# A hybrid encoder layer on one core: prefix sums by TensorE with the first list in halves, more places for x and the decay table, and the first h split inside the first stage

**Profile.** One profiled execution on the slowest core, in us unless ns is written; L12 is line 12 of the kernel. 1 busy time (PEld: TensorE's weight loads), 2 busy tenths in 40 slices (PEclk: granted clock), 3 DMA queues, 4 the chain that ended last, 5 costly groups with the idle time before them and its releaser, 6 DMA issues.

```text
span 3459.5 us, 47682 instructions
## 1 busy us (share of the span) xinstructions
PE 3112.2 (90%) x16830; PEld 2527.8 (73%) x16830; DVE 1848.5 (53%) x2593; ACT 1350.2 (39%) x1930; POOL 284.4 (8%) x400
## 2 busy tenths in 40 slices
PE   5789999999477799999999998549999999999997
PEld 2377777777222588888788886249999999999996
DVE  7445656565233434335335335466666666666774
ACT  3543333333233323223223224224444444544654
POOL 1100000000100100100001001000000000100021
PEclk9989999999788899999999999769999999999998
DMA  4743333232788523534424426326666666667895
GB/s 160 307 168 100 126 100 125 94 125 97 212 248 269 213 93 127 172 97 141 158 92 163 136 93 212 143 73 213 200 206 213 205 211 201 200 218 245 292 304 183
DMA packets 163661, 599.55 MB, mean 173 GB/s; under 512 B 19006, under 2 KB 19646, under 8 KB 158702
## 3 DMA queue, kind: packets, MB, share of 16 engines
q1 hardware_dynamic: 115968, 406.29, 35.5%
q0 software_dynamic: 47568, 191.59, 17.1%
HBM read 495.04 MB, written 104.86 MB: 173 GB/s over the span
## 4 chain that ended last, share of the span: by engine, by line
PE 74%; DMA 9%; DVE 8%; issue 5%; ACT 3%; POOL 1%; POOLq 0%; SPq 0%; ACTq 0%; DVEq 0%
PE psum L906 23%; PE psum L908 23%; PE psum L907 23%; DMA fft_in<-a_u_scratch 2%; DMA decay<-in_decay_dram 1%; PE psum L1095 1%; ACT w_hi L1279 1%; DMA piece<-br_scratch 1%; PE psum L1242 1%; DMA acc_scratch<-y_t,idx_late 1%; DVE small L1782 1%; ACT prob L1396 1%; DMA z_in<-z_scratch 0%; PE psum L1204 0%; DMA acc_scratch<-y_late,idx_late 0%
## 5 line engine op out<-in xcount | busy, mean ns | idle before, releaser
L1625 DVE TENSOR_TENSOR w_lo<-w_raw,w_hi 128x1024 fp32r<-128x1024 f32 x664 | 811.9, 1224 | 746.7 <-ACT w_hi L1279 729.0
L1279 ACT ACTIVATE w_hi<-w_raw 128x1024 fp32r<-128x1024 f32 x664 | 698.1, 1052 | 365.7 <-PE psum L908 348.7
L906 PE MATMUL psum<-xin_lo,w_hi 128*128 128x256 f32 x2048 | 582.0, 284 | 7.8 <-DVE w_lo L1625 6.2
L906 PE MATMUL psum<-h_lo,w_hi 128*128 128x512 f32 x1408 | 561.8, 399 | 25.8 <-DVE h_lo L1726 15.2
L908 PE MATMUL psum<-xin_hi,w_lo 128*128 128x256 f32 x2048 | 581.3, 284 | 0.0
L907 PE MATMUL psum<-xin_hi,w_hi 128*128 128x256 f32 x2048 | 578.8, 283 | 0.0
L907 PE MATMUL psum<-h_hi,w_hi 128*128 128x512 f32 x1408 | 558.0, 396 | 0.0
L908 PE MATMUL psum<-h_hi,w_lo 128*128 128x512 f32 x1408 | 557.7, 396 | 0.0
L906 PEld LDWEIGHTS psum<-xin_lo,w_hi 128*128 128x128 f32 x2048 | 388.6, 190 | 9.1 <-DVE w_lo L1625 6.4
L907 PEld LDWEIGHTS psum<-xin_hi,w_hi 128*128 128x128 f32 x2048 | 388.5, 190 | 0.6
L908 PEld LDWEIGHTS psum<-xin_hi,w_lo 128*128 128x128 f32 x2048 | 387.4, 189 | 0.0
(11 more groups left out here) (335 smaller groups left out, 4145.7 us busy)
## 6 DMA issues: line engine op xcount, KB each, us to landing
w_raw<-in_moe_blocks_dram SPq DMA_DIRECT2D x380, 512.0 KB, 4.2
w_raw<-in_p_blocks_dram SPq DMA_DIRECT2D x260, 512.0 KB, 3.5
piece<-br_scratch POOLq DMA_DIRECT2D x30, 512.0 KB, 6.2
hT_scratch<-h_stage POOLq DMA_DIRECT2D x5, 2048.0 KB, 13.9
h_raw<-hT_scratch POOLq DMA_DIRECT2D x20, 512.0 KB, 6.2
piece<-hT_scratch POOLq DMA_DIRECT2D x20, 512.0 KB, 9.2
x_in<-in_x_dram POOLq DMA_DIRECT2D x16, 512.0 KB, 5.3
decay<-in_decay_dram POOLq DMA_DIRECT2D x8, 1024.0 KB, 9.7
```

What stands on the lines that cost most here:

```text
L906: pe.matmul(o, a[0], c[1], start=first, stop=False)
L1279: act.activation(b.whi[slot], b.raw[slot], ACT.Copy).then_inc(s.hi_ready, 1)
L1625: dve.tensor_tensor(b.wlo[slot], b.raw[slot], b.whi[slot].bitcast(F32), ALU.subtract).then_inc(s.w_ready, 1)
```

**Old kernel.**

- median of 3 runs: 3460.3 us (3458.4 to 3461.6)
- the profiled execution: 3461.17 us, span 3459.5 us
- mean granted clock of PE: 0.959 of full speed
- busy: PE, DVE, ACT, POOL: 90%, 53%, 39%, 8%
- chain that ended last: PE 74%, DMA 9%, DVE 8%, issue 5%, ACT 3%, POOL 1%
- DMA: 599.55 MB, 173 GB/s over the span

**Task.**

```python
h = rms_norm(x, norm1_g[l])
cols = h @ w_in[l]
a = spatial_gating(...)                      # gMLP
filt = hyena_filters(L, ...)                 # small MLP on positions, times exp(-t * deltas)
hb = hyena_branch(..., filt, ...)            # long convolution, by FFT
c = memory_attention(..., rms_norm(mem, mem_norm_g[l]), w_kv[l])
...
x = x + merged @ w_out[l]
h = rms_norm(x, norm2_g[l])
x = x + expert_choice_moe(h, ...)
return rms_norm(x, final_g)
```

**Modification.** Three groups of edits. **In the first stage** x gets four places and the decay table three; the new ones lie where keys and values are written later. Loads run that much further ahead. The first h chunk is loaded into `h_first` (the place of `ah_stage`) after the last a_h store and split by ACT and DVE ahead of the barrier, and PE no longer waits at the barrier:

```diff
-        if n >= 2:
-            pool.wait_ge(s.xs_ready, n - 1)
+        if n >= 4:
+            pool.wait_ge(s.xs_ready, n - 3)
...
-        if g >= 2:
-            pool.wait_ge(s.kt_ready, 4 * (g - 1))
-        pool.dma_start(b.decay[:, g % 2, :], t["decay"][:, g, :]).then_inc(s.dec[g % 2], 16)
+        if g >= 3:
+            pool.wait_ge(s.kt_ready, 4 * (g - 2))
+        pool.dma_start(b.decay[g % 3], t["decay"][:, g, :]).then_inc(s.dec[g % 3], 16)
     load_x(0)
+    load_decay(0)
     load_x(1)
-    load_decay(0)
     load_decay(1)
+    load_x(2)
+    load_decay(2)
+    load_x(3)
     for n in range(19):
-        if n + 2 < 18:
-            load_x(n + 2)
+        if n + 4 < 18:
+            load_x(n + 4)
...
-            if g + 2 < 8:
-                load_decay(g + 2)
+            if g + 3 < 8:
+                load_decay(g + 3)
...
     pool.wait_ge(s.ah[1], 64)
+    for j in range(4):
+        pool.dma_start(b.h_first[:, j, :], d.hT[0, :, j * BLK:(j + 1) * BLK]).then_inc(s.h_in[j], 16)
...
     pool.drain().then_inc(s.phase_end, 1)
...
-    for j in range(4):
-        pool.dma_start(b.h_raw[:, j, :], d.hT[0, :, j * BLK:(j + 1) * BLK]).then_inc(s.h_in[j], 16)
...
-    pe.wait_ge(s.main_free, m_of[("value", 1)] + 1)
     pe.drain().then_inc(s.phase_end, 1)
-    pe.wait_ge(s.phase_end, 4)
...
         act.activation(b.pair_tmp, m, ACT.Copy).then_inc(s.main_free, 1)
+    for j in range(4):
+        act.wait_ge(s.h_in[j], 16)
+        act.activation(b.h_hi[:, 2 * j:2 * j + 2, :], b.h_first[:, j, :].rearrange("p (k c) -> p k c", k=2), ACT.Copy).then_inc(s.h_hi_done, 1)
     act.drain().then_inc(s.phase_end, 1)
...
+    for j in range(4):
+        dve.wait_ge(s.h_hi_done, pieces.step())
+        if j:
+            dve.wait_ge(s.h_split, j)
+        dve.tensor_tensor(b.h_lo[:, 2 * j:2 * j + 2, :], b.h_first[:, j, :].rearrange("p (k c) -> p k c", k=2),
+                          b.h_hi[:, 2 * j:2 * j + 2, :].bitcast(F32), ALU.subtract).then_inc(s.h_split, 1)
     dve.drain().then_inc(s.phase_end, 1)
```

**In the expert choice** PE sums the totals and accumulates the shifted totals onto the places itself, so the doubling steps of DVE go:

```diff
-    pe.matmul(b.aux[0], b.lower_b, masks, start=True, stop=True).then_inc(s.places_full, 1)
-    pe.matmul(b.aux[1], b.ones_b, masks, start=True, stop=True).then_inc(s.totals_full, 1)
+    for t in range(TILES):
+        mm = pe.matmul(b.aux[1][:, 0:E], b.ones_b, b.masks[:, 0, :, t], start=t == 0, stop=t == TILES - 1)
+    mm.then_inc(s.totals_full, 1)
+    places = b.aux[0].rearrange("p (e t) -> p e t", t=TILES)
+    pe.matmul(b.aux[0], b.lower_b, masks, start=True, stop=False)
+    every = b.masks.rearrange("p m e t -> p (m e) t")
+    for step in range(1, TILES):
+        mm = pe.matmul(places[:, :, step:], b.ones_b, every[:, :, 0:TILES - step], start=False, stop=step == TILES - 1)
+    mm.then_inc(s.places_full, 1)
...
     dve.wait_ge(s.totals_full, 1)
-    done(dve.tensor_copy(b.total, b.aux[1].rearrange("p (e t) -> p e t", t=TILES)))
-    src, bufs = b.total, [b.sum_a, b.sum_b]
-    for n, step in enumerate((1, 2, 4, 8)):
...
+    done(dve.tensor_scalar(b.total, b.aux[1][:, 0:E], seq, None, ALU.subtract))
     dve.wait_ge(s.places_full, 1)
-    done(dve.tensor_tensor(b.above, b.aux[0].rearrange("p (e t) -> p e t", t=TILES), b.sum_a, ALU.add))
...
+    done(dve.tensor_tensor(b.above[:, E:], above[:, E:], b.total.unsqueeze(2).to_broadcast([P, E, TILES]), ALU.add))
+    dve.scalar_tensor_tensor(out=b.above[:, 0:E], in0=above[:, 0:E], scalar=seq, in1=b.masks[:, 0], op0=ALU.subtract, op1=ALU.mult).then_inc(s.place_ready, 1)
+    done(dve.tensor_tensor(b.above[:, E:], b.above[:, E:], b.masks[:, 1], ALU.mult))
```

The first expert's list is made in halves of 128 places, each gathered as soon as it is read, and the quarters of its rows are transposed into two banks by turns:

```diff
-    one_hot(0)
-    read_list(0)
+    hot(slice(0, TILES), slice(0, P)).then_inc(s.onehot_ready, 1)
+    done(hot(slice(0, TILES // 2), slice(P, CAP)))
+    dve.wait_ge(s.list_full, 1)
+    read_rows(0).then_inc(s.idx_ready, 1)
+    hot(slice(TILES // 2, TILES), slice(P, CAP)).then_inc(s.onehot_ready, 1)
+    dve.wait_ge(s.list_full, 2)
+    read_rows(1).then_inc(s.idx_ready, 1)
...
-    pool.wait_ge(s.idx_ready, 1)
-    gather()
+    for h in range(2):
+        pool.wait_ge(s.idx_ready, h + 1)
+        pool.indirect_dma_start(out=b.gathered[:, h], out_offset=None, in_=d.h2,
+                                in_offset=bass.IndirectOffsetOnAxis(ap=b.idx_next[:, h:h + 1], axis=0)).then_inc(s.gathered[h], 16)
...
+        if q >= 2:
+            pe.wait_ge(s.xin_ready, q - 1)
+        for k in range(4):
+            mm = pe.transpose([b.turned, b.aux[0]][q % 2][:, k * P:(k + 1) * P], b.gathered[:, q // 2, (4 * (q % 2) + k) * P:(4 * (q % 2) + k + 1) * P], b.ident)
```

More of the change, by code:

```diff
@@ L192, in layout @@
     b.v_lo = put("v_lo", [2, 512], F32R)
-    after_kv = at[0]
+    after_kv, at[0] = at[0], phase
+    decay_first = put("decay_first", [4 * HYW])
+    x_first = put("x_first", [2, D])
+    assert at[0] == after_kv
     k3_at = at[0]
@@ L196, in layout @@
     k3_end = at[0]
-    b.decay = put("decay", [2, 4 * HYW])
+    decay = put("decay", [2, 4 * HYW])
+    b.decay = [decay[:, 0], decay[:, 1], decay_first]
     b.kt = put("kt", [2, HYW])
+    ah_at = at[0]
     b.ah_stage = put("ah_stage", [2, 4 * HYW])
-    b.x_in = put("x_in", [2, D])
+    after_ah, at[0] = at[0], ah_at
+    b.h_first = put("h_first", [4, BLK])
+    at[0] = after_ah
+    x_in = put("x_in", [2, D])
+    b.x_in = [x_in[:, 0], x_in[:, 1], x_first[:, 0], x_first[:, 1]]
     b.square = put("square", [D])
@@ L323, in layout @@
     b.above = put("above", [2 * E, TILES])
-    b.sum_a = put("sum_a", [2 * E, TILES])
-    b.sum_b = put("sum_b", [2 * E, TILES])
-    b.total = put("total", [2 * E, TILES])
+    b.total = put("total", [E])
     b.rest = put("rest", [E, TILES])
@@ L1073, in tensor_choice, with list_half @@
     masks = b.masks.rearrange("p m e t -> p (m e t)")
[L1074 to L1086 removed]
+    for t in range(TILES):
[7 more added lines that the diff above has]
+    mm.then_inc(s.places_full, 1)
+def tensor_experts(pe, b, s, main, blocks, take_block, product, next_main):
+    def list_half(e, h):
+        for tile in range(TILES):
+            mm = pe.matmul(b.score[:, h * 8:h * 8 + 5], b.onehot[:, tile, h * P:(h + 1) * P],
+                           b.values[:, bass.ds(e, 1), tile, :].rearrange("p o v -> p (o v)"), start=tile == 0, stop=tile == TILES - 1)
+        return mm
+    def make_list(e):
+        pe.wait_ge(s.onehot_ready, e + 2)
+        list_half(e, 0)
+        list_half(e, 1).then_inc(s.list_full, 1)
     def turn(q, e):
@@ L1343, in scalar_program @@
         act.activation(b.pair_tmp, m, ACT.Copy).then_inc(s.main_free, 1)
+    done, main, chunk, pieces, pairs, conv, nb, turned, aux, squares = (Count() for _ in range(10))
+    for j in range(4):
+        act.wait_ge(s.h_in[j], 16)
+        act.activation(b.h_hi[:, 2 * j:2 * j + 2, :], b.h_first[:, j, :].rearrange("p (k c) -> p k c", k=2), ACT.Copy).then_inc(s.h_hi_done, 1)
     act.drain().then_inc(s.phase_end, 1)
     act.wait_ge(s.phase_end, 4)
-    done, main, chunk, pieces, pairs, conv, nb, turned, aux, squares = (Count() for _ in range(10))
     done.n = 8
@@ L1356, in input_hi @@
                        ).then_inc(s.h_hi_done, 1)
-    act.wait_ge(s.block_done, done.value())
-    for j in range(4):
-        input_hi(j)
     with repeat(act, NCH, [(his, 24), (done, 24), (main, 24), (chunk, 1), (pairs, 4), (conv, 12), (nb, 8), (turned, 8), (aux, 12)]):
@@ L1701, in vector_program @@
         dve.tensor_tensor(b.v_lo[:, v, :], b.pair_tmp, b.v_hi[:, v, :].bitcast(F32), ALU.subtract).then_inc(s.pair_done, 1)
+    main, chunk, pieces, score, turned, aux, conv, norm = (Count() for _ in range(8))
+    dve.wait_ge(s.main_full, m_of[("filt", T2 - 1)] + 1)
+    for j in range(4):
[4 more added lines that the diff above has]
+                          b.h_hi[:, 2 * j:2 * j + 2, :].bitcast(F32), ALU.subtract).then_inc(s.h_split, 1)
     dve.drain().then_inc(s.phase_end, 1)
     dve.wait_ge(s.phase_end, 4)
-    main, chunk, pieces, score, turned, aux, conv, norm = (Count() for _ in range(8))
     main.n = m_of[("pad", 0)]
```

107 lines of the change are left out of this document (54 added, 53 removed).

**Effect.** The edit saved 1.1% of the run time.

| kernel | median us | runs | ratio to the kernel before, 95% interval |
|---|---|---|---|
| before | 3460.95 | 4 | |
| after, first set | 3423.66 (3420.69 to 3427.2) | 4 | 0.9886 [0.9874, 0.9898] |
| after, second set, beside 7 runs of before at 3461.3 | 3427.25 (3425.57 to 3430.07) | 4 | 0.9903 [0.9887, 0.992] |

The change is faster by 1.0 to 1.1%: 37.3 us between the medians of the first set, 34.0 in the second. The profiled executions take 3461.17 and 3427.2 us, their spans 3459.5 and 3425.5: 34.0 us. The sum that was predicted was 38.6. The profiled execution of after is the slowest of its set. So the parts are read one by one.

What follows compares the result with a forecast made beforehand. TensorE, busy 90% of the span, was taken as the bound, with losses at late transfers and stage ends. Gains 22.0 + 5.4 + 11.2 = 38.6 us off 3461.2 gave 3422.6, forecast 3422 us, range 3414 to 3437.

Steps and rivals of the forecast that it cites:

- Part 1: First stage's loop: four places for x and three for decay, asked for earlier, gain 22.0 us (17.2 to 22.8).
- DMA rival: First stage's loop: lead doesn't help, 6.05 us per iteration, gain of 10, total 3434 us; chance 15%.
- the order of the queue: First stage's loop: POOL's queue moves transfers in issue order, so an x tile stood behind a 2 MB hT store.
- Part 2: End of first stage: first h split moved ahead of the barrier, PE starts on h 5.4 us earlier (0 to 7.4).
- the cover of the h loads: Before the barrier: key and value products cover for over 20 us the 10 to 12 us of hT stores ahead.
- the middle value: First h products: 5.4 us taken between 0 (loads late) and 7.4 (PE stays at full clock).
- Part 3: Expert choice: prefix sums moved from DVE to shifted matmuls on PE, one-hot starts 4.6 us earlier.
- The dear bound: Prefix sums: each of sixteen matmuls takes 0.61 us, PE ends at 2278, 5.8 us lost, total 3428; chance 10%.
- the slower rival: Prefix sums: 3840 broken columns cost over 42 us, kernel slower, 3469 us at 13 ns a column; chance 3%.
- Part 4: First expert: list in halves, two banks for transposes, gain 6.6 us; T is the one-hot's start.
- a gather lands 4.34 us after issue: First expert: both half gathers land 4.34 us after issue, at T + 8.6 and T + 11.2, T the one-hot's start.
- All on the path: Whole kernel: all 38.6 us shorten the total, since every later stage starts from these ends and PE is full there.

Runs made afterwards that it cites:

- runs with one lead each: The changed kernel with only x asked for four tiles ahead, decay late as before: 3442.61 us; with only decay asked for three groups ahead, x late: 3448.67 us.
- fillers: The changed kernel plus unused identity transposes where PE idles: 3418.37 us; with more of them between the masks and the first expert: 3415.69 us.
- the whole list: The changed kernel with the first one-hot in one piece, both gathers issued behind the whole list: 3430.29 us.
- the whole one-hot first: The changed kernel with DVE finishing the whole one-hot before it reads the first half list: 3431.38 us.

**Why the prediction was right, and where not.**

- **Part 1, 22.0 us: right in size, and in its mechanism but for two readings.** The sixteenth scaling came at 138.63, predicted 138.7 with no DMA wait. The first reading that was off is the queue's rate, which was to fall short of what the loop asks for and leave a difference for the lead to hide. At the 419 GB/s from 100 to 120 us the 8.39 MB of four iterations take 20.0 us, as long as the iterations do: there was hardly a difference to hide, and no wait came at the end of the loop. The DMA rival falls. By the Trainium skill ("DMA: Bandwidth & Descriptors", the section on where 436 GB/s comes from) transfers between HBM and SBUF would have been held at about 358 GB/s, a core's half of what its stack gives two cores; this trace, of one core, disagrees, with 419 over 20 us. The second: the prediction put both waits down to one limit, the order of the queue. The runs with one lead each showed two separate late requests, of which either alone holds the loop at nearly the old pace.
- **Not foreseen: the end of the loop.** In one of two profiles of after the clock falls there and 2.3 us go. The term says 22.0, the two profiles 21.2 and 23.5. That 22.0 lies between them is luck in part: it is 0.8 us below the 22.8 that the places could give because a tile might come late, and none did.
- **Part 2, 5.4 us: right**, 5.57 at PE's first h product when it was undone, 4.75 at the first q copy. PE started 2.32 us behind pair_tmp, predicted 2.44; the cover of the h loads held, and the half clock stayed, as the middle value assumed.
- **Part 3, 4.6 us: the size a little off, 5.2.** The term that was mis-sized is PE's end: the allowance for gaps and drain was too large. PE ended 4.05 us after its first matmul on the masks (2247.92), predicted 4.5. The dear bound and the slower rival fall: the broken pattern costs 8% at 1.00. The Trainium skill ("PSUM — Partial Sum Buffer", Specifications) says that any non-contiguous pattern slows matmuls significantly; what this chip shows is 1.97 against 1.82 us.
- **Part 4, 6.6 us: 0.75 too much.** The step that failed is "a gather lands 4.34 us after issue". That was the first gather of the trace before; in after the two rows are turned 5.03 and 5.48 us after their issues. The first took 0.7 longer at its issue, beside the one-hot; the second of the two had landed 5.3 us after its issue in the trace of before too. The second half was turned from T + 12.1 on, predicted 11.2. Both delays count: in the second profile of after PE waited there, at T + 12.0, not for the rows but for the bank that the first half still held (0.72 us, until DVE's subtraction).
- **"All on the path": right for the parts (39.0 us with the stretch of memory products), not for the total.** The untouched middle took 3.7 us more and the experts 0.8, which no step had. Over the 14 profiles the middle differs by up to 11.6 us, more than any of parts 2 to 4. Whether a part of those 4 us belongs to the change stays open. So it is luck in part that the first set's median lies 1.7 us from the forecast of 3422; the second set of the same program lies 5.3 above it.

**What to carry to other kernels.**

Where two engines each wait for a late transfer of their own, as here, lead for one of them alone wins little, since the other keeps the pace; the gain comes with the second, so both are tried together and apart. A gap of some 5 us on PE cost twice here, once as a gap and once as half clock behind it; where PE has nothing to do and the chain must pass through other engines, harmless matmuls in the gap gave back the second part. A piece worth 5 us in a kernel whose untouched part differs by 10 is measured by rows around it, not by the time.

**What the runs showed of the hardware that was not expected.**

- **The clock behind a gap.** After 4.8 to 10.4 us of idle, ahead of the memory products and of the first h, PE came back at 0.50 in the profiles of before and of both sets of after. After 2.2 us at the end of the loop it fell in three profiles of eight, after 2.8 us in four of the other five; in the profile of before it held there through 3.08 and 3.48 us. With fillers in the gaps, 0.12 us apart, and 1.3 us of idle left, it stayed at 1.00.
- **DVE's one-hot holds up POOL's gather.** 1.74 to 1.75 us beside it in all eleven profiles that have the halves in this order, 1.03 without it in three (before, the whole list, the whole one-hot first). The Trainium skill ("SBUF — State Buffer", "SBUF: two separate sides") says that a DVE operation with two inputs in SBUF, against a GpSimd operation that reads SBUF, takes the port pair that the two share for its whole length, if it starts first; the trace agrees: the one-hot ran 0.84 us into the gather, which took 0.72 longer.
- **The second of two gathers lands later after its issue than the first, where no one-hot runs beside POOL**: 5.2 to 5.3 against 4.2 to 4.4 us in those three profiles. Where one does, the first lands at 4.9 to 5.2 and the second at 4.8 to 5.7 us, and in two of eleven profiles the second is the quicker. Why was not tried.
